# The last rotary product of each chunk moved one chunk later in VectorE's order, with three buffers for first products and three for roots

## The chip, the cores and the metric

One Trainium2 chip, all 8 cores. Each core runs the same program on one batch element (the batch is 8). The time is the device time of the slowest core in microseconds, a median over runs.

## What is computed

One transformer layer over x of 4096 positions and 1024 channels per core, cut to what matters here:

```
h = rms_norm(x, g_mix);  proj = h @ w_in            # pool part u (512), then q, k, v (8 heads of 64)
q = rope(rms_norm(q, q_norm_g));  k = rope(rms_norm(k, k_norm_g))
attn = moba_attention(q, k, v)                      # own block of 256 plus the top 3 of the earlier ones
x = x + concat(pool_mixer(u), attn) @ w_out
x = x + cross_attention(rms_norm(x, g_xattn), rms_norm(mem, g_mem))   # 4 heads of 256, 256 memory positions
x = x + (silu(conv3(h @ w_up)[gate]) * conv3(h @ w_up)[value]) @ w_down   # h = rms_norm(x, g_ffn)
```

The change concerns `rope(rms_norm(.))` of q and k. For a chunk of 128 channels (two heads) by 512 positions, the kernel computes (X * g * cos + rot(X * g) * sin) * r, where r is the inverse root of the mean square over each head.

## The kernel before, in words

Everything is held transposed: channels on the 128 partitions, positions along the free axis. The 4096 positions are cut into 8 tiles of T = 512. The loop over i runs from -1 to 7, and each turn has two stages. `middle(i)` finishes tile i's mixer (output projection, residual add, norm, the whole cross-attention) and at the same time projects q, k and v of tile a = i + 1. `stretch(i)` does tile a's self-attention interleaved with tile i's feed-forward. "Tile i" below is the turn i. For i = -1 (the first stage) the middle prepares the memory's keys and values instead of the cross-attention, for i = 7 there is no tile ahead.

Five programs, one per engine (SP, GpSimd, TensorE, ScalarE, VectorE), each with its own order written out by hand, are joined by semaphores that count up. The middle is so ordered in all of them. Each `dma_start` of weights sits in GpSimd's queue: `refill(key)` loads the weight slab five places ahead into a ring of five slots (L465), waiting until TensorE has used the slot and until an earlier store from it is through. While a slab is used for the first time, which is up to and including tile 0, it also stores it as bfloat16 for the later tiles (`kept_d`, L471).

The steps of a chunk n of tile a (n = 0 to 3 are keys, 4 to 7 queries, two heads each):

- TensorE `qk_project(a, n)`: 8 matmuls (L594) into bank 4 + n % 2. `qk_squares` (L659) sums the squares over each head, `qk_rotate` (L665) applies the rotation matrix. It has one bank, so the rotation n waits for `t2(n-1)`.
- ScalarE `qk(a, n)`: squares and a scaled copy of the projection (L1029, L1030). `qk_root(a, n)`: the inverse root r into R2s by Ln and Exp (L981, L983).
- VectorE `t1(a, n)` (L1280): first product, projection times gain times cos, into T1s; it frees the projection's bank. `t2(a, n)` (L1285): the rotated times sin, into T2s.
- GpSimd `rope_add(a, n)` (L479): T1s += T2s. It stands in GpSimd's queue between the refills; add(7) stands behind the refill that waits for TensorE's fourth group of values.
- VectorE `fin(a, n)`: last product, T1s times R2s, written as two halves, for keys into KN (L1298) and for queries into QTA (L1302). It waits for the add and for the root.

Between them VectorE computes the normed input HT of tile i in 8 chunks (`norm`, L1264, from XT and the root R_N, all in SBUF), which TensorE's first cross-attention head needs chunk by chunk (`xq_project`, L719: for its first half each matmul k waits for HT chunk k, then 8 more for its second half). `xqd(hd)` (L1336) multiplies the cross-attention's query head by its root, which is ScalarE's `xq_root(hd)`. Only from `xod` on (L1345) does VectorE go back to the cross-attention's result. TensorE's order from the normed input on is, for hd = 0 to 3: xq_project(hd), rotate(hd+2), squares(hd+3), qk_project(hd+4), xq_squares(hd); then scores and rotate(6), values(0), values(1), squares(7) and so on (`values`, L674). values(0) and values(1) use the banks that t1(6) and t1(7) free.

VectorE's order in `middle` before: t1(0), HT 0-1, t1(1), t2(0), HT 2-3, fin(0), t1(2), HT 4-7, t2(1), fin(1), t1(3), t2(2), fin(2), then for hd = 0 to 3: xqd(hd), t1(hd+4), t2(hd+3), fin(hd+3); then t2(7), fin(7), xod(0) and so on.

T1s, T2s and R2s have two buffers each. `t1(n)` and `qk_root(n)` therefore wait for `fin(n-2)`. R_1 holds the root of the mixer's norm; it is written and used in `stretch` (for the first two tiles at the head of the middle). ACC is GpSimd's running sum of squares for that norm, filled by `square(a, c)` in `stretch`.

Of the kernel before, what the change touches and what calls it, by code (L numbers as in the profile page):

```python
# [11 lines left out]
ALU = mybir.AluOpType  # L12
# [15 lines left out]
V_GMIX, V_GX, V_GMEM, V_GFFN, V_PSC, V_QG, V_KG, V_XQG, V_XKG, V_CW, V_CB, NV = 0, 8, 16, 24, 32, 36, 37, 38, 40, 42, 174, 218  # L28
# [135 lines left out]
def build_program():  # L164
# [29 lines left out]
    def sb(name, shape, dt):  # L194
        return nc.alloc_sbuf_tensor(name, list(shape), dt)
# [15 lines left out]
    R_1 = sb("R_1", [P, T], F32)  # L211
    SQX = sb("SQX", [P, 2, T], BF16)
    ACC = sb("ACC", [P, T], F32)
# [18 lines left out]
    def f32(at, n):  # L232
        return SCR[:, at:at + n]

    def bf(at, n):
        return SCR[:, at:at + n // 2].bitcast(BF16)
# [16 lines left out]
    R2x = [f32(4096 + 512 * j, 512) for j in range(2)]  # L253
    RDEN = f32(5120, 512)
    MTF = f32(0, 2048).rearrange("p (c t) -> p c t", c=8)
    T1s = [f32(5632 + 512 * j, 512) for j in range(2)]
    T2s = [f32(6656 + 512 * j, 512) for j in range(2)]
    R2s = [f32(7680 + 512 * j, 512) for j in range(2)]
    XSB = bf(8704, 1024).rearrange("p (s t) -> p s t", s=2)
    G_ = f32(9216, 128)  # L260
    M8 = f32(9344, 64)
# [1 line left out]
    COS, SIN = f32(9408, 512), f32(9920, 512)  # L263
# [11 lines left out]
    PSB = [DD[k // 2][:, (k % 2) * 512:(k % 2 + 1) * 512] for k in range(8)]  # L275
    B_O, B_ROT, B_SQ = 4, 6, 7

    def vcol(c):
        return VEC[:, c:c + 1]

    def sem(name):
        return es.enter_context(nc.semaphore(name))
# [17 lines left out]
    a_sm, a_rm, a_s1, a_rn1, a_sa, a_r2, a_xsb, a_v, a_bias, a_pt = (  # L300
        sem(n) for n in ("a_sm", "a_rm", "a_s1", "a_rn1", "a_sa", "a_r2", "a_xsb", "a_v", "a_bias", "a_pt"))
# [3 lines left out]
    v_init, v_mh, v_mk, v_mv, v_ht1, v_t1, v_t2, v_fin, v_km, v_g, v_bb, v_pl, v_end, v_mix, a_end = (  # L305
        sem(n) for n in ("v_init", "v_mh", "v_mk", "v_mv", "v_ht1", "v_t1", "v_t2", "v_fin", "v_km", "v_g", "v_bb",
                         "v_pl", "v_end", "v_mix", "a_end"))
# [3 lines left out]
    g_add, g_sum, g_mul, g_sq, g_own = (sem(n) for n in ("g_add", "g_sum", "g_mul", "g_sq", "g_own"))  # L311
# [19 lines left out]
    for i in range(-1, NT):  # L331
        a = i + 1
# [112 lines left out]
    def pool_program(pool):  # L445
# [3 lines left out]
        def own(ins):  # L449

            ins.then_inc(g_own, 1)
            own_n[0] += 1

        def own_wait():
            pool.wait_ge(g_own, own_n[0])
# [20 lines left out]

        def rope_add(a, n):
            pool.wait_ge(v_t2, 8 * a + n + 1)
            pool.tensor_tensor(T1s[n % 2], T1s[n % 2], T2s[n % 2], op=ALU.add).then_inc(g_add, 1)  # L479

        def middle(i):
            a, main, ahead = i + 1, i >= 0, i + 1 < NT
# [52 lines left out]
        def square(a, c):  # L535

            pool.wait_ge(ld_xs[c % 4], 16 * ((16 * (a - 1) + c) // 4 + 1))
            x = XS[:, c % 4, :]
            if c == 0:
                pool.tensor_tensor(ACC[:], x, x, op=ALU.mult).then_inc(g_sq, 1)  # L540
                return
            own(pool.tensor_tensor(x, x, x, op=ALU.mult))
            own_wait()
            pool.wait_ge(g_sq, 8 * (a - 1) + c)
            if c < 7:
                pool.tensor_tensor(ACC[:], ACC[:], x, op=ALU.add).then_inc(g_sq, 1)
                return
            if a >= 2:
                pool.wait_ge(pe_sx, 8 * (a - 1))
            else:  # L550
                pool.wait_ge(pe_s1, 8)
            pool.tensor_tensor(SQX[:, 0, :], ACC[:], x, op=ALU.add).then_inc(g_sq, 1)
# [8 lines left out]
        for i in range(-1, NT):  # L561
            a = i + 1
# [412 lines left out]
    def act_program(act):  # L975
# [3 lines left out]
        def inverse_root(dst, acc, mean_of, done, count):  # L979

            act.activation(dst, acc, AF.Ln, bias=VEPS, scale=1.0 / mean_of).then_inc(done, 1)  # L981
            act.wait_ge(done, count + 1)
            act.activation(dst, dst, AF.Exp, scale=-0.5).then_inc(done, 1)  # L983
# [47 lines left out]

        def qk_root(a, n):
            act.wait_ge(pe_sa, 8 * a + n + 1)
            if n >= 2:
                act.wait_ge(v_fin, 8 * a + n - 1)
            inverse_root(R2s[n % 2], PSB[B_SQ], 64.0, a_r2, 16 * a + 2 * n)

        def values(a, g):
            act.wait_ge(pe_v, 8 * a + g + 1)
# [165 lines left out]
    def dve_program(dve):  # L1205
# [54 lines left out]
        def norm(i, which, chunks):  # L1260
            for c in chunks:
                if c == 0:
                    dve.wait_ge(a_rn, 4 * i + 2 * which + 2)
                dve.scalar_tensor_tensor(HT[:, c, :], XT[:, c, :], vcol((V_GFFN if which else V_GX) + c), R_N[:],  # L1264
                                         op0=ALU.mult, op1=ALU.mult).then_inc(v_ht, 1)

        def add(i, which, oc):
            if which == 0:
                dve.wait_ge(ld_x[oc], 16 * (i + 1))
            dve.wait_ge(pe_xw if which else pe_wo, 8 * i + oc + 1)  # L1270
            dve.tensor_tensor(XT[:, oc, :], PSB[oc % 3], XT[:, oc, :], op=ALU.add).then_inc(v_xadd, 1)  # L1271

        def t1(a, n):
            if n == 0:
                dve.wait_ge(ld_cos, 16 * (a + 1))
                dve.wait_ge(ld_sin, 16 * (a + 1))
            dve.wait_ge(a_xsb, 8 * a + n + 1)
            if n >= 2:
                dve.wait_ge(v_fin, 8 * a + n - 1)
            dve.scalar_tensor_tensor(T1s[n % 2], PSB[4 + n % 2], vcol(V_KG if n < 4 else V_QG), COS, op0=ALU.mult,  # L1280
                                     op1=ALU.mult).then_inc(v_t1, 1)

        def t2(a, n):
            dve.wait_ge(pe_rot, 8 * a + n + 1)
            dve.tensor_tensor(T2s[n % 2], PSB[B_ROT], SIN, op=ALU.mult).then_inc(v_t2, 1)  # L1285

        def fin(a, n):
            T1, R2 = T1s[n % 2], R2s[n % 2]
            dve.wait_ge(g_add, 8 * a + n + 1)
            dve.wait_ge(a_r2, 16 * a + 2 * n + 2)  # L1290
            if n == 0 and a:
                dve.wait_ge(st_k, 64 * a)
            if n == 4 and a:
                dve.wait_ge(pe_s, UNIT0[a])
            for par in range(2):
                if n < 4:
                    x, z = 256 * par, 256 * par + 256
                    last = dve.scalar_tensor_tensor(KN[:, n, x:z], T1[:, x:z], 1.0, R2[:, x:z], op0=ALU.mult, op1=ALU.mult,  # L1298
                                                    accum_out=KMF[:, n, par:par + 1])
                else:  # L1300
                    h, lo, hi = 2 * (n % 4) + par, 64 * par, 64 * par + 64
                    last = dve.tensor_tensor(QTA[0:64, h, :], T1[lo:hi, :], R2[lo:hi, :], op=ALU.mult)  # L1302
            last.then_inc(v_fin, 1)
# [43 lines left out]
        def middle(i):  # L1347
            a, main, ahead = i + 1, i >= 0, i + 1 < NT
            for c in range(KC):
                if ahead and a < 2:  # L1350
                    first_norm(a, c)
                if main:
                    add(i, 0, c)
            if not ahead:
                norm(i, 0, range(8))
                for hd in range(4):
                    xqd(i, hd)
                for hd in range(4):
                    xod(i, hd)
                for oc in range(8):  # L1360
                    add(i, 1, oc)
                norm(i, 1, range(8))
                return
            if not main:
                memory_norm()
            t1(a, 0)
            if main:
                norm(i, 0, (0, 1))
            t1(a, 1)
            t2(a, 0)  # L1370
            if main:
                norm(i, 0, (2, 3))
            fin(a, 0)
            t1(a, 2)
            if main:
                norm(i, 0, (4, 5, 6, 7))
            t2(a, 1)
            fin(a, 1)
            t1(a, 3)
            t2(a, 2)  # L1380
            fin(a, 2)
            for hd in range(4):
                if main:
                    xqd(i, hd)
                else:
                    memory_keys(hd)
                t1(a, hd + 4)
                t2(a, hd + 3)
                fin(a, hd + 3)
                if hd == 0:  # L1390
                    key_means(a)
            t2(a, 7)
            fin(a, 7)
            if not main:
                memory_values()
            if main:
                for hd in range(4):
                    xod(i, hd)
                for oc in range(8):
                    add(i, 1, oc)  # L1400
                    if a >= 2 and oc in (0, 1, 3, 4):
                        masks(a, (0, 1, 3, 4).index(oc))
                norm(i, 1, range(8))
# [190 lines left out]
```

## Time and profile before

| what | value |
|---|---|
| median of 3 runs | 2602.97 us (2601.15 to 2777.96) |
| profiled execution, whole | 2607.97 us |
| its span on the slowest core (1) | 2606.9 us (cores: 2588.0 to 2606.9) |
| mean granted TensorE clock, core 1 | 0.955 |
| instructions of core 1 | 39870 |
| moved by DMA | 348.82 MB, mean 134 GB/s |

The profiled execution lies 5.0 us above the median. In the rows a line number is the kernel's; times are microseconds from the span's start, "mean ns" and the durations of one line (min, median, max) are nanoseconds. In a timeline row, what stands in brackets is how long the engine stood idle ahead of the row and whose work ended that. "x4" means four instructions merged into one row, from the start of the first to the end of the last. SCR is one scratch tile that holds T1s, T2s, R2s, COS, XQ and others; dd is PSUM.

### The profile page before, as it was taken

The page shows a single profiled execution, that of the slowest core. Times are in us where ns is not written, and L with a number is a line of the kernel's source. Part 1 is how long each engine was busy: PE and PEld are TensorE (multiplying, and loading weights), DVE is VectorE, ACT ScalarE, POOL GpSimd, SP SyncE. Part 2 cuts the span into 40 slices and gives each one's busy share as a digit, 9 for nine tenths or more (in the row PEclk, how much of TensorE's full clock was granted, in tenths as well). Part 3 has the DMA queues.
Part 4 walks back from the last instruction along what each step waited for, and adds up shares of the span by engine and source line. Part 5 has one row for each costly group of instructions (what it writes and reads, how often), then busy time and mean ns, then how long its engine had stood idle before and what let it go on. Part 6 is the DMA issues. An engine that isn't in the chain of part 4 may idle for free.

```text
span 2606.9 us, 39870 instructions; the slowest of 8 cores (2588.0 to 2606.9 us)
## 1 busy us (share of the span) xinstructions
PE 2268.7 (87%) x10815; PEld 1024.8 (39%) x10815; DVE 1494.3 (57%) x2661; ACT 1445.8 (55%) x2498; POOL 855.3 (33%) x1081
## 2 busy tenths in 40 slices
PE   4658877788899889988999989999899998999799
PEld 1423333343344434443444434444344443444233
DVE  4455676266765677465764556545565455562384
ACT  3326444166545666366763667646777367783452
POOL 2343463224532254123532144222342223221042
PEclk9879989899999999999999999999999999999999
DMA  7847788833456333643345424454233542226234
GB/s 144 164 124 166 166 188 189 224 126 104 119 149 190 98 117 98 211 133 103 102 142 179 120 90 116 126 174 125 87 108 117 177 117 83 81 77 190 74 122 138
DMA packets 118628, 348.82 MB, mean 134 GB/s; under 512 B 15728, under 2 KB 21616, under 8 KB 117872
## 3 DMA queue, kind: packets, MB, share of 16 engines
q0 software_dynamic: 70496, 254.87, 35.7%
q1 hardware_dynamic: 47920, 91.39, 12.5%
q8 instruction: 100, 1.64, 0.3%
q14 instruction: 112, 0.92, 0.1%
HBM read 329.99 MB, written 48.76 MB: 145 GB/s over the span
## 4 chain that ended last, share of the span: by engine, by line
PE 58%; DVE 12%; issue 10%; DMA 7%; ACT 6%; POOL 5%; DVEq 0%; ACTq 0%; SPq 0%; POOLq 0%
PE dd L594 22%; PE dd L948 10%; PE dd L907 6%; PE dd L887 6%; DMA kept_d<-WR 5%; PE dd L719 4%; DVE SCR L1436 2%; DVE SCR L1494 2%; PE dd L771 2%; PE dd L674 2%; POOL SCR L529 2%; ACT PT L1170 2%; PE dd L892 1%; POOL SCR L577 1%; DVE SCR L1478 1%
## 5 line engine op out<-in xcount | busy, mean ns | idle before, releaser
L594 PE MATMUL dd<-HT,WR 128*128 128x512 bf16 (+1 forms) x3648 | 917.7, 389 | 81.7 <-DVE SCR L1441 68.5
L465 POOL DMA_DIRECT2D WR<-kept_d x448 | 249.6, 557 | 1003.8 <-PE dd L594 391.8
L594 PEld LDWEIGHTS dd<-HT,WR 128*128 128x128 bf16 x3648 | 356.2, 100 | 529.2 <-issue 165.0
L1170 ACT ACTIVATE PT<-dd 128x1024 bf16<-128x1024 f32 (+4 forms) x472 | 384.6, 827 | 175.3 <-PE dd L894 94.3
L1436 DVE SCALAR_TENSOR_TENSOR SCR<-dd,VEC,SCR 128x511 f32<-128x511 f32 x352 | 263.0, 747 | 264.4 <-ACT ZZ L1191 263.4
L577 POOL TENSOR_TENSOR SCR<-SCR 128x512 f32<-128x512 f32 x176 | 225.0, 1278 | 373.7 <-DVE SCR L1441 336.4
L948 PE MATMUL dd<-SCR,WR 128*128 128x512 bf16 x1408 | 328.8, 384 | 19.8 <-DMA WR<-w_dn 17.0
L1190 ACT ACTIVATE SCR<-dd,VEC 128x512 f32<-128x512 f32 x352 | 274.2, 780 | 111.7 <-PE dd L594 107.5
L887 PE MATMUL dd<-QTA,KR 80*128 80x512 bf16 x896 | 272.7, 387 | 52.0 <-ACT PT L1170 30.6
L1439 DVE SCALAR_TENSOR_TENSOR SCR<-dd,VEC,SCR 128x510 f32<-128x510 f32 x352 | 263.5, 749 | 38.2 <-DVE SCR L1436 1.8
L1017 ACT ACTIVATE SCR<-XT 128x512 bf16<-128x512 f32 x128 | 80.8, 631 | 307.8 <-DVE XT L1271 297.6
L1196 ACT ACTIVATE SCR<-SCR 128x512 f32<-128x512 f32 x176 | 111.1, 631 | 201.1 <-DVE SCR L1478 200.1
L1170 ACT ACTIVATE SCR<-dd 128x1024 bf16<-128x1024 f32 (+4 forms) x232 | 180.0, 776 | 70.4 <-PE dd L894 38.8
L948 PEld LDWEIGHTS dd<-SCR,WR 128*128 128x128 bf16 x1408 | 137.4, 98 | 188.4 <-issue 33.1
L907 PE MATMUL dd<-PT,VA 128*128 128x512 bf16 x628 | 191.0, 385 | 5.5 <-DVE SCR L1489 5.3
L1271 DVE TENSOR_TENSOR XT<-dd,XT 128x512 f32<-128x512 f32 x128 | 88.5, 691 | 131.5 <-PE dd L594 72.3
L719 PE MATMUL dd<-HT,WR 128*128 128x512 bf16 x512 | 137.4, 413 | 22.8 <-DVE HT L1264 21.3
L887 PEld LDWEIGHTS dd<-QTA,KR 80*128 80x128 bf16 x896 | 85.0, 99 | 173.9 <-issue 88.9
L1430 DVE TENSOR_TENSOR OST<-dd,XT 128x512 f32<-128x512 f32 x64 | 44.2, 690 | 183.5 <-PE dd L948 168.5
L1478 DVE SCALAR_TENSOR_TENSOR SCR<-SCR 128x512 bf16<-128x512 f32 x176 | 121.6, 691 | 8.9 <-POOL SCR L577 6.7
L771 PE MATMUL dd<-SCR,WR 128*128 128x512 bf16 x512 | 120.9, 379 | 4.8 <-DVE SCR L1345 4.8
L594 PE MATMUL dd<-MIX,WR 128*128 128x512 bf16 x512 | 120.5, 384 | 2.7 <-DMA WR<-kept_d 2.7
(137 smaller groups left out, 2807.2 us busy)
## 6 DMA issues: line engine op xcount, KB each, us to landing
WR<-kept_d POOLq DMA_DIRECT2D x252, 512.0 KB, 4.2
WR<-kept_d POOLq DMA_DIRECT2D x112, 352.0 KB, 4.1
XS<-xT SPq DMA_DIRECT2D x112, 256.0 KB, 5.0
WR<-kept_d POOLq DMA_DIRECT2D x84, 256.0 KB, 3.2
kept_d<-WR POOLq DMA_DIRECT2D x36, 512.0 KB, 8.7
XT<-xT SPq DMA_DIRECT2D x64, 256.0 KB, 6.2
yT<-OST SPq DMA_DIRECT2D x64, 256.0 KB, 6.0
WR<-w_up POOLq DMA_DIRECT2D x22, 512.0 KB, 8.9
```

The costliest lines, as they stand in the source:

```text
L465: pool.dma_start(out=w_slot(n), in_=loads[n][0]).then_inc(ld_w[n % SLOTS], 16)
L577: pool.tensor_tensor(VL[m % 2], GA[m % 2], VL[m % 2], op=ALU.mult).then_inc(g_mul, 1)
L594: mm = pe.matmul(PSB[bank][:, 0:cols], wt[:, k, cc * 128:(cc + 1) * 128], src[:, k, 0:cols], start=(k == 0), stop=(k == KC - 1))
L719: mm = pe.matmul(PSB[2 * (hd % 2) + dc], wt[:, k, dc * 128:(dc + 1) * 128], HT[:, k, :], start=(k == 0), stop=(k == KC - 1))
L771: mm = pe.matmul(PSB[oc % 3], wt[:, k, (oc % 2) * 128:(oc % 2 + 1) * 128], XO[:, k, :], start=(k == 0), stop=(k == KC - 1))
L887: mm = pe.matmul(sd[:, e * T:(e + 1) * T], KR[0:80, h % 2, (kt + e) * 128:(kt + e + 1) * 128], QTA[0:80, h, :], start=True, stop=True)
L907: mm = pe.matmul(PSB[B_O], values_and_ones(kt + e, h), PT3[m % 3][:, e * T:(e + 1) * T], start=(kt + e == 0), stop=False)
L948: mm = pe.matmul(PSB[bank], wt[:, k % 11, :], ACTT[:, k, :], start=(k == 0), stop=(k == NC - 1))
L1170: act.activation(PT3[m % 3][:, q0:end], DD[m % 2][:, q0:end], AF.Exp, scale=0.125).then_inc(a_pt, 1)
L1190: act.activation(dst, pp, AF.Identity, bias=vcol(V_CB + ch), scale=vcol(V_CW + ch * 3 + 2))
L1436: own(dve.scalar_tensor_tensor(A[:, 1:T], pp[:, 0:T - 1], vcol(V_CW + ch * 3 + 1), A[:, 1:T], op0=ALU.mult, op1=ALU.add))
L1439: own(dve.scalar_tensor_tensor(A[:, 2:T], pp[:, 0:T - 2], vcol(V_CW + ch * 3), A[:, 2:T], op0=ALU.mult, op1=ALU.add))
```

## The change

VectorE's `fin(n)` moves one chunk later, behind t2(n+1): the new order is t1(0), HT 0-1, t1(1), t2(0), HT 2-3, t1(2), fin(0), HT 4-5, t2(1), HT 6-7, t1(3), fin(1), t2(2), then for hd = 0 to 3: xqd(hd), t1(hd+4), t2(hd+3), fin(hd+2); then t2(7), fin(6), fin(7). The key means come at hd = 1 instead of 0. T1s gets ACC as its third buffer and R2s gets R_1; `t1(n)` and `qk_root(n)` wait for fin(n-3), and GpSimd's first square of a tile waits for the eight `fin` of the tile before, since it writes ACC.

```diff
-    T1s = [f32(5632 + 512 * j, 512) for j in range(2)]
+    T1s = [f32(5632, 512), f32(6144, 512), ACC[:]]
     T2s = [f32(6656 + 512 * j, 512) for j in range(2)]
-    R2s = [f32(7680 + 512 * j, 512) for j in range(2)]
+    R2s = [f32(7680, 512), f32(8192, 512), R_1[:]]
...
         def rope_add(a, n):
             pool.wait_ge(v_t2, 8 * a + n + 1)
-            pool.tensor_tensor(T1s[n % 2], T1s[n % 2], T2s[n % 2], op=ALU.add).then_inc(g_add, 1)
+            pool.tensor_tensor(T1s[n % 3], T1s[n % 3], T2s[n % 2], op=ALU.add).then_inc(g_add, 1)
...
             if c == 0:
+                pool.wait_ge(v_fin, 8 * a)
                 pool.tensor_tensor(ACC[:], x, x, op=ALU.mult).then_inc(g_sq, 1)
...
         def qk_root(a, n):
             act.wait_ge(pe_sa, 8 * a + n + 1)
-            if n >= 2:
-                act.wait_ge(v_fin, 8 * a + n - 1)
-            inverse_root(R2s[n % 2], PSB[B_SQ], 64.0, a_r2, 16 * a + 2 * n)
+            if n >= 3:
+                act.wait_ge(v_fin, 8 * a + n - 2)
+            inverse_root(R2s[n % 3], PSB[B_SQ], 64.0, a_r2, 16 * a + 2 * n)
...
             dve.wait_ge(a_xsb, 8 * a + n + 1)
-            if n >= 2:
-                dve.wait_ge(v_fin, 8 * a + n - 1)
-            dve.scalar_tensor_tensor(T1s[n % 2], PSB[4 + n % 2], vcol(V_KG if n < 4 else V_QG), COS, op0=ALU.mult,
+            if n >= 3:
+                dve.wait_ge(v_fin, 8 * a + n - 2)
+            dve.scalar_tensor_tensor(T1s[n % 3], PSB[4 + n % 2], vcol(V_KG if n < 4 else V_QG), COS, op0=ALU.mult,
                                      op1=ALU.mult).then_inc(v_t1, 1)
...
         def fin(a, n):
-            T1, R2 = T1s[n % 2], R2s[n % 2]
+            T1, R2 = T1s[n % 3], R2s[n % 3]
...
             t2(a, 0)
             if main:
                 norm(i, 0, (2, 3))
+            t1(a, 2)
             fin(a, 0)
-            t1(a, 2)
-            if main:
-                norm(i, 0, (4, 5, 6, 7))
+            if main:
+                norm(i, 0, (4, 5))
             t2(a, 1)
+            if main:
+                norm(i, 0, (6, 7))
+            t1(a, 3)
             fin(a, 1)
-            t1(a, 3)
             t2(a, 2)
-            fin(a, 2)
             for hd in range(4):
                 if main:
                     xqd(i, hd)
...
                 t1(a, hd + 4)
                 t2(a, hd + 3)
-                fin(a, hd + 3)
-                if hd == 0:
+                fin(a, hd + 2)
+                if hd == 1:
                     key_means(a)
             t2(a, 7)
+            fin(a, 6)
             fin(a, 7)
```

## Rows read from the trace of the kernel before

**Rows 1.** Part 1 of the page, core 1.
```profile
PE 2268.7 (87%) x10815; PEld 1024.8 (39%) x10815; DVE 1494.3 (57%) x2661; ACT 1445.8 (55%) x2498; POOL 855.3 (33%) x1081
```

**Rows 2.** Waits, whole span: waiter <- releaser, us in total, times, longest.
```profile
DVE QTA L1302 <- POOL SCR L479: 75.7, 32, 5.1
...
DVE SCR L1298 <- POOL SCR L479: 50.8, 27, 4.9
...
PE dd L674 <- DVE SCR L1280: 27.9, 8, 6.7
...
PE dd L719 <- DVE HT L1264: 21.3, 17, 3.8
```

**Rows 3.** Timeline of TensorE, tile 4: start us, us, engine line op.
```profile
1419.45 0.38 PE L719 MATMUL dd<-HT,WR 128*128 128x512 bf16 x1 [1.84 <-DVE HT L1264]
...
1420.78 4.08 PE L719 MATMUL dd<-HT,WR 128*128 128x512 bf16 x10 [0.29 <-DVE HT L1264]
1424.69 0.38 PE L665 MATMUL dd<-SCR,CB 128*128 128x512 bf16 x1
...
1430.73 0.38 PE L665 MATMUL dd<-SCR,CB 128*128 128x512 bf16 x1
...
1450.15 1.03 PE L674 MATMUL dd<-WR,HT 128*128 128x256 bf16 x8 [2.62 <-DVE SCR L1280]
```

**Rows 4.** Timeline of VectorE, tile 4.
```profile
1414.67 2.42 DVE L1264 SCALAR_TENSOR_TENSOR HT<-XT,VEC,R_N 128x512 bf16<-128x512 f32 x2
...
1418.56 2.73 DVE L1264 SCALAR_TENSOR_TENSOR HT<-XT,VEC,R_N 128x512 bf16<-128x512 f32 x4
1421.21 0.68 DVE L1285 TENSOR_TENSOR SCR<-dd,SCR 128x512 f32<-128x512 f32 x1
...
1447.93 1.41 DVE L1336 SCALAR_TENSOR_TENSOR SCR<-dd,VEC,SCR 128x512 bf16<-128x512 f32 x2 [0.41 <-ACT SCR L983]
...
1458.48 1.38 DVE L1302 TENSOR_TENSOR QTA<-SCR 64x512 bf16<-64x512 f32 x2 [4.19 <-POOL SCR L479]
```

**Rows 5.** Timeline of GpSimd, tile 4.
```profile
1414.91 1.64 POOL L479 TENSOR_TENSOR SCR<-SCR 128x512 f32<-128x512 f32 x1 [0.22 <-DVE SCR L1285]
```

**Rows 6.** Timeline, tile 5: VectorE's HT pair, then GpSimd's add.
```profile
1736.69 1.41 DVE L1264 SCALAR_TENSOR_TENSOR HT<-XT,VEC,R_N 128x512 bf16<-128x512 f32 x2
...
1738.04 1.28 POOL L479 TENSOR_TENSOR SCR<-SCR 128x512 f32<-128x512 f32 x1
```

**Rows 7.** Lines 1264 and 1280: duration ns min/median/max, first and last start.
```profile
L1264 DVE SCALAR_TENSOR_TENSOR HT<-XT,VEC,R_N x128: 743/747/1764, 199.6 to 2478.8; 128x512 bf16<-128x512 f32 x128
...
L1280 DVE SCALAR_TENSOR_TENSOR SCR<-dd,VEC,SCR x64: 739/744/752, 46.0 to 2110.2; 128x512 f32<-128x512 f32 x64
```

**Rows 8.** Windows, TensorE, tiles 3 and 4: us, busy, PEclk, DMA share, GB/s.
```profile
1115.30:1119.10 3.80, 3.80 (x10) 0.50 0.02 7
1421.40:1423.40 2.00, 1.96 (x5) 0.50 0.00 0
```

**Rows 9.** Timeline, tile 0: VectorE (two), ScalarE's root, TensorE.
```profile
205.83 0.42 DVE L1298 SCALAR_TENSOR_TENSOR SCR<-SCR 128x256 bf16<-128x256 f32 x1 [2.27 <-POOL SCR L479]
...
238.53 1.38 DVE L1302 TENSOR_TENSOR QTA<-SCR 64x512 bf16<-64x512 f32 x2 [3.26 <-POOL SCR L479]
...
236.03 0.63 ACT L983 ACTIVATE SCR<-SCR 128x512 f32<-128x512 f32 x1
...
242.16 1.87 PE L674 MATMUL dd<-WR,HT 128*128 128x256 bf16 x8 [5.47 <-DVE SCR L1280]
```

**Rows 10.** First stage: TensorE's timeline, then the chain that ended last.
```profile
89.16 1.87 PE L674 MATMUL dd<-WR,HT 128*128 128x256 bf16 x8 [6.72 <-DVE SCR L1280]
...
74.86 7.06 DMA kept_d<-WR
...
101.26 10.06 DMA WR<-w_u
```

**Rows 11.** Timeline of VectorE, tile 6.
```profile
2117.78 1.38 DVE L1302 TENSOR_TENSOR QTA<-SCR 64x512 bf16<-64x512 f32 x2 [2.51 <-POOL SCR L479]
```

## The prediction

> **What bounds the kernel now.** I first read the busy shares of the page [rows 1]: TensorE is busy 2268.7 of 2606.9 us, VectorE only 1494.3. So a change of VectorE's order can win only where TensorE stands still for VectorE. The waits say how much that is [rows 2]. VectorE stands in `fin` (lines 1298 and 1302) 50.8 + 75.7 = 126.5 us for GpSimd's add; that is what the change goes at. But TensorE's own waits in this stage are small: 27.9 us for `t1` (line 1280, in `values`) and 21.3 us for the normed input HT (line 1264, in `xq_project`). These 49 us are all there is to win or to enlarge.
>
> Then I read one stage engine by engine, tile 4. TensorE [rows 3] gets through HT chunks 0 to 3, waits 1.84 us for chunk 4 and 0.29 for each next one. From the rotation at 1424.69 it doesn't stop: the next one comes at 1430.73, a period of 6.04 us for 28 matmuls (16 of xq, 8 of qk, a rotation, three for squares), 0.216 each. At 1450.15 it has waited 2.62 us for `t1(7)`. VectorE in the same stage [rows 4]: `fin(5)` first waited for its add, yet `xqd(3)` behind it still waited 0.41 us, for ScalarE's root. So even without the wait in `fin`, `xqd(3)`, `t1(7)` behind it, and TensorE's 2.62 us stay where they are. In the steady part VectorE's waits are slack.
>
> **The change, part by part.**
>
> *The four middle chunks (hd 0 to 3), tiles 1 to 6.* Each `fin` moves one chunk back, so its add is long done. Nothing is removed from TensorE's path: 0, or 0.1 us per tile where the root isn't last. Cover: if TensorE's dense row were shorter than VectorE's chunk, the `fin` wait would count. VectorE's chunk afterwards is xqd 1.41 + t1 0.74 + t2 0.68 + fin 1.38 (durations of [rows 4, 7]), 4.2 us.
>
> *A collision that the old order avoided.* Until now VectorE stood idle while GpSimd added, except once per tile: `add(0)` runs beside HT chunks 2 and 3. There the pair took 2.42 us and the add 1.64 [rows 4, 5]; in tile 5, where the add started at 1738.04 and the pair ended at 1738.10, the pair took 1.41 and the add 1.28 [rows 6]. So an HT product beside an add loses 1.0 us, and the add 0.4. Over the whole run the longest HT product is 1764 ns against a median of 747, while `t1`, which reads PSUM and one SBUF tile, never exceeds 752 [rows 7]. I take it that VectorE's operations with both inputs in SBUF (HT, `fin`) stop while GpSimd adds, and those with one in PSUM (t1, t2, xqd) don't.
> The Trainium skill ("SBUF — State Buffer", section Who interferes with whom) says that a VectorE instruction with two SBUF inputs and a GpSimd instruction that reads SBUF exclude each other, the second to start being fully blocked until the first is through. By that rule the trace agrees: 1.0 us is what is left of the add when the second HT product comes. The rule speaks against this change, which starts every `fin`, and HT chunk 6, next to a fresh add; without it the sum below would be 7 us lower.
>
> For the chunks this makes VectorE's 4.2 us into 5.2 (the add takes the gap between the two halves of `fin`), still under 6.04: hidden.
>
> *The front: HT chunks 4 to 7.* Before: fin(0), t1(2), HT 4,5,6,7, t2(1). After: t1(2), fin(0), HT 4,5, t2(1), HT 6,7. Chunk 4 comes at the same time, since the same two steps stand ahead of it. Chunks 6 and 7 come 0.68 later (t2 [rows 4]). And t2(1) now releases add(1) at HT 6: by the case of add(0), HT 7 ends another 1.0 later. TensorE needs chunk 7 before the last eight products of its second half, with nothing else in its order to do: 0.7 + 1.0 = 1.7 us per tile. Lower bound 0.7 (no collision), upper 2.7 (both products held up).
>
> *The clock.* After the waits on HT, TensorE runs at 0.50 of full speed, 1.2 GHz (1421.4 to 1423.4; in tile 3 1115.3 to 1119.1, so to the end of xq's first head) [rows 8], and the dense row behind is at full speed. Chunk 7's product and the eight after it take 9 x 0.43 (twice 0.216) = 3.9 us at half speed, 9 x 0.216 = 1.9 at full. Tile 4 had them in 3.25: from 1421.44, one HT product (a quarter of 2.73, [rows 4]) behind chunk 6 at 1420.78, to 1424.69 [rows 3]. With 1.7 us more of waiting ahead they may all be slow: +0.6 in a tile like 4, nothing in one like 3. I take 0.4; bounds -1.3 (all at full speed) and +0.6.
>
> *Tile 5 and tile 0.* There `fin(0)` itself waited (in tile 5 from the pair's end at 1738.10 past the add's at 1739.32 [rows 6]; in tile 0 2.27 us [rows 9]), and t1(2) now goes into that wait: -0.7 each.
>
> *Tile 0, its end.* Here weights are stored for later tiles, and GpSimd's queue holds the adds up. `fin(5)` waited 3.26 us, `xqd(3)` went right behind its end at 239.9, and TensorE stood 5.47 us for t1(7). ScalarE's root was done at 236.66 [rows 9]. With `fin(5)` behind it, xqd(3) starts at 236.76: -3.2 us. Late next is that root, so the wait falls to about 2.3, as in the other tiles.
>
> *The first stage (tile -1).* TensorE waited 6.72 us for t1(7), for the same reason. This goes too, but behind it stands a chain of DMAs that no `fin` feeds: stores from 74.86 (7.06 us) on, each holding GpSimd's next load, then the load of w_u at 101.26, 10.06 us long, and u's projection waits for it to land at 111.3 [rows 10]. I cost it 0; bounds -6.7 and +1.
>
> *fin(6), fin(7).* `fin(7)` waited for a GpSimd add queued behind a weight load that TensorE's values release, 4.19 us in tile 4 [rows 4]: unchanged, and `fin(6)` fits into the wait. Where the wait was only 2.51 (tile 6 [rows 11]; two more like it) they touch: +0.3 in three tiles.
>
> *Buffers and waits.* Third buffers are ACC and R_1, both dead in this stage. `t1` and `qk_root` wait for fin(n-3), which stands in VectorE's order where fin(n-2) stood: no gain, no loss. GpSimd's new wait at the first square is for eight `fin` of the stage ahead, over before the stretch starts; behind it in that queue stand weight loads, and they aren't held. SP's queue stores the four keys about one chunk (6.04 us) later and sends the key loads and the next tile's loads behind them, all of it for the stretch, for which the rest of the middle is left. All 0; if that cover were gone, one chunk.
>
> **The sum.** Tiles 1, 2, 3, 4, 6: 5 x (1.7 + 0.4) = 10.5. Tile 5: 2.1 - 0.7 = 1.4. Tile 0: 2.1 - 0.7 - 3.2 = -1.8. Ends: 3 x 0.3 = 0.9. First stage 0. Together +11.0 us. The profiled execution took 2607.97, which would give 2619.0; it lies 5.0 above the median of the runs, 2602.97, which gives 2614.0. I forecast 2614.
>
> **The rivals.**
> 1. *The queue is what counts, 2597 us.* The 6.72 of the first stage come through, and HT 7 suffers only t2's 0.7. Then -6.7 - 3.2 - 1.4 + 7 x 0.7 = -6.4, from 2603: 2597. For it: the share of waits that goes is large, 126.5 us. Against it: w_u's landing, and the 1.0 us that rows 4 and 6 differ by.
> 2. *Hidden, 2603 us.* HT 7 comes late, but a later wait (for t1(7), for the roots, for a DMA) takes the 1.7 us up. Against it: that wait hangs on TensorE's own eighth projection, which shifts with it.
> 3. *VectorE becomes the bound, slower, 2628 us.* If each half of `fin` is held up by 1.0, not one of them, VectorE's chunk takes 6.2 us, and from 6.04 on TensorE waits in every chunk. With some 0.5 us (0.2 and ScalarE's root behind it) for each of four chunks in seven tiles: 14 on top of 2614. For it: HT and `fin` both read two SBUF tiles. Against it: `fin`'s first half starts before the add is released.
> 4. *The change does less than it says*, because a `fin` still finds its add undone: then the wait stays in `fin`, and HT's delay stands, 2614 again.
>
> **How the numbers follow.** Forecast (with 4) 0.57, rival 1 0.2, rival 2 0.13, rival 3 0.1. The forecast alone spans +1 (11.0 less 7 x 1.0 for the collision and 7 x 0.4 for the clock) to +18 (11.0 and 7 x 1.0, both products held up), so 2604 to 2621. The 8 in 10 have to reach further on both sides: down to rival 1, since the first stage's 6.7 is the largest single unknown, and up to just under rival 3: 2597 to 2627. About 2%, 52 us, is what a measurement of this kernel can tell from no change; no case reaches it: faster 0.01, within 0.98, slower 0.01.
>
> **What the new profile would show.** Right: VectorE's waits in `fin` for the add fall from 126.5 us to under 40; `fin` halves or HT products of 1.7 us appear by the dozen; TensorE's waits for HT grow from 21 to about 33 us; the period stays 6.04; its waits for t1 fall from 27.9 to about 18, with u's projection still at 111 us. Wrong: HT 7 without a long product beside the add; a shorter period; u's projection at 105 us; or waits of TensorE for t2 or xqd in the middle chunks.

## The result, and the profile after

The median of the changed kernel is 2614.1 us (2612.0 to 2617.0, five runs), against 2603.8 for the kernel before: ratio 1.004, 95% interval 1.0026 to 1.0054. It is 0.4% slower, well within 2%. The forecast was 2614.

The slowest of eight cores is a noisy number, so I also use a steadier one. Each run lists the span of each core; the mean over its eight cores, averaged over the runs, is 2606.1 us after (5 runs) and 2595.5 before (23 runs beside the first four experiments): +10.6, with a standard error below 1. It is called the eight-core mean below; an experiment's is given as the difference to the runs of the kernel before beside it (2595.5, then 2596.7 from the fifth and 2599.2 from the ninth on). A run in which a core's granted clock was under 0.949 is left out of it; the ratios leave out fewer, so each of the first five experiments has one run in the ratio that isn't in the mean (with it, -9.1 would be -7.7 and -20.2 would be -17.7), and the plain medians of the last two kernels (2730.1 and 2589.6 us) say little. The changed kernel did not run beside the experiments, and the mean of the kernel before moved by up to 3.7 us between them (2595.5 to 2599.2), so a difference between two of these differences can be off by some us more than its standard error. The profiled execution of the changed kernel took 2617.0 us, its slowest core (6) 2616.0; its own eight-core mean is 2604.5, that of the one before 2599.6. So this pair of profiles shows only 4.9 of the 10.6.

First the waits of the changed kernel, whole span, core 6. Every line number in this region is one higher than before.

```profile
DVE SCR L1337 <- ACT SCR L984: 74.7, 32, 5.9
...
PE dd L720 <- DVE HT L1265: 32.1, 29, 3.8
...
DVE QTA L1303 <- POOL SCR L479: 24.4, 10, 6.1
...
DVE SCR L1299 <- POOL SCR L479: 9.3, 4, 5.6
...
PE dd L675 <- DVE SCR L1281: 18.8, 8, 2.9
```

`fin` waits for the add 24.4 us with queries and 9.3 with keys, 33.7 against 126.5 [rows 2]. VectorE mostly waits one step later instead, in `xqd` for ScalarE's root: 74.7 us. TensorE's waits are the ones that count: for t1 27.9 became 18.8, for HT 21.3 became 32.1.

VectorE at the front of tile 4, where [rows 4] showed four HT products in 2.73 us:

```profile
1422.47 0.74 DVE L1281 SCALAR_TENSOR_TENSOR ACC<-dd,VEC,SCR 128x512 f32<-128x512 f32 x1
...
1423.82 1.40 DVE L1265 SCALAR_TENSOR_TENSOR HT<-XT,VEC,R_N 128x512 bf16<-128x512 f32 x2
1425.14 0.68 DVE L1286 TENSOR_TENSOR SCR<-dd,SCR 128x512 f32<-128x512 f32 x1
1425.74 2.40 DVE L1265 SCALAR_TENSOR_TENSOR HT<-XT,VEC,R_N 128x512 bf16<-128x512 f32 x2
```

GpSimd's add(1), released by that t2:

```profile
1425.98 1.62 POOL L479 TENSOR_TENSOR SCR<-SCR 128x512 f32<-128x512 f32 x1 [3.24 <-DVE SCR L1286]
```

And TensorE, which answers to [rows 3]:

```profile
1424.70 0.38 PE L720 MATMUL dd<-HT,WR 128*128 128x512 bf16 x1 [1.59 <-DVE HT L1265]
1425.37 0.38 PE L720 MATMUL dd<-HT,WR 128*128 128x512 bf16 x1 [0.29 <-DVE HT L1265]
1426.63 0.59 PE L720 MATMUL dd<-HT,WR 128*128 128x512 bf16 x1 [0.88 <-DVE HT L1265]
1428.29 4.00 PE L720 MATMUL dd<-HT,WR 128*128 128x512 bf16 x9 [1.08 <-DVE HT L1265]
1432.09 0.63 PE L666 MATMUL dd<-SCR,CB 128*128 128x512 bf16 x1
```

Read the brackets downwards. TensorE waits 1.59 us for chunk 4 (before 1.84) and 0.29 for chunk 5, as it did; chunk 6 has t2 ahead of it (0.88), and chunk 7 has the add beside it (1.08). From chunk 4's product to the rotation it takes 7.39 us, where it took 5.24.

Behind it, in VectorE's steady chunks of tile 4:

```profile
1449.60 1.41 DVE L1337 SCALAR_TENSOR_TENSOR SCR<-dd,VEC,SCR 128x512 bf16<-128x512 f32 x2 [1.18 <-ACT SCR L984]
...
1452.18 2.35 DVE L1303 TENSOR_TENSOR QTA<-SCR 64x512 bf16<-64x512 f32 x2
1455.63 1.41 DVE L1337 SCALAR_TENSOR_TENSOR SCR<-dd,VEC,SCR 128x512 bf16<-128x512 f32 x2 [1.10 <-ACT SCR L984]
```

The pair in `fin` takes 2.35 us instead of 1.38: one half is held up, not both. On this core that is so in 26 of the 64 `fin` pairs, four in each of tiles 1 to 6, and in no pair are both halves held. The chunk ends at 1454.53, 4.93 us after it began, and VectorE still waits 1.10 for the root. TensorE's period stays 6.04, in these rows:

```profile
1438.44 0.38 PE L666 MATMUL dd<-SCR,CB 128*128 128x512 bf16 x1
...
1444.48 0.38 PE L666 MATMUL dd<-SCR,CB 128*128 128x512 bf16 x1
```

Tile 0's wait for t1(7) [rows 9], and the first stage's with what follows it [rows 10], TensorE:

```profile
242.46 1.03 PE L675 MATMUL dd<-WR,HT 128*128 128x256 bf16 x8 [2.61 <-DVE SCR L1281]
...
82.78 1.03 PE L675 MATMUL dd<-WR,HT 128*128 128x256 bf16 x8 [0.26 <-DVE SCR L1281]
...
113.35 1.87 PE L595 MATMUL dd<-HT,WR 128*128 128x512 bf16 x4 [2.52 <-DMA WR<-w_u]
```

5.47 became 2.61, and 6.72 became 0.26. But u's projection still waits for w_u, and starts no earlier than the 111.3 us of before.

Where the time went, from the starts of the rotations (L665, now L666) and of the output projections, summed over tiles where several are named, as means over cores 1, 3, 5 and 7 of the two profiles. "Output product" is the first matmul of the cross-attention's output projection (L771, now L772):

| stretch | before | after | difference |
|---|---|---|---|
| first stage, rotation 0 to 7 | 43.0 | 36.0 | -7.0 |
| start until tile 0's output projection | 174.5 | 175.5 | +1.0 |
| tile 0, rotation 0 to 2 (the front) | 14.0 | 15.4 | +1.4 |
| tile 0, rotation 5 to output product | 28.9 | 24.0 | -5.0 |
| tiles 1 to 6, rotation 0 to 2 | 80.8 | 90.3 | +9.5 |
| tiles 1 to 6, rotation 5 to output product | 143.7 | 141.5 | -2.2 |
| all the rest together | | | +1.1 |
| end of TensorE's last matmul | 2594.4 | 2600.2 | +5.8 |

(The first row lies inside the second and isn't added.)

### The profile page after: what moved, and what is told of

The parts are those of the page before. It is cut to its first block, busy times and chain, and to the rows that moved or that the text cites. A ratio compares the mean times of both kernels' runs of the same rounds, so it can differ in the third digit from the quotient of the medians.

```text
span 2616.0 us, 39861 instructions; the slowest of 8 cores (2595.2 to 2616.0 us)
## 1 busy us (share of the span) xinstructions
PE 2269.8 (87%) x10815; PEld 1024.9 (39%) x10815; DVE 1524.5 (58%) x2661; ACT 1441.1 (55%) x2498; POOL 862.8 (33%) x1081
## 4 chain that ended last, share of the span: by engine, by line
PE 57%; DVE 13%; issue 10%; DMA 7%; ACT 6%; POOL 6%; DVEq 0%; ACTq 0%; SPq 0%; POOLq 0%
PE dd L595 21%; PE dd L949 10%; PE dd L908 6%; PE dd L888 6%; DMA kept_d<-WR 5%; PE dd L720 5%; DVE SCR L1439 3%; PE dd L772 2%; DVE SCR L1497 2%; POOL SCR L578 2%; POOL SCR L529 2%; ACT PT L1171 2%; PE dd L893 1%; PE dd L675 1%; DVE SCR L1442 1%
## 5 line engine op out<-in xcount | busy, mean ns | idle before, releaser
L949 PE MATMUL dd<-SCR,WR 128*128 128x512 bf16 x1408 | 327.6, 383 | 18.8 <-DMA WR<-w_dn 16.0
L720 PE MATMUL dd<-HT,WR 128*128 128x512 bf16 x512 | 138.3, 416 | 32.6 <-DVE HT L1265 32.1
L772 PE MATMUL dd<-SCR,WR 128*128 128x512 bf16 x512 | 120.9, 379 | 4.5 <-DVE SCR L1346 4.5
```

The source lines that it names most:

```text
L720: mm = pe.matmul(PSB[2 * (hd % 2) + dc], wt[:, k, dc * 128:(dc + 1) * 128], HT[:, k, :], start=(k == 0), stop=(k == KC - 1))
L772: mm = pe.matmul(PSB[oc % 3], wt[:, k, (oc % 2) * 128:(oc % 2 + 1) * 128], XO[:, k, :], start=(k == 0), stop=(k == KC - 1))
L949: mm = pe.matmul(PSB[bank], wt[:, k % 11, :], ACTT[:, k, :], start=(k == 0), stop=(k == NC - 1))
```

## The experiments

Theory A is that of the prediction: all of the loss sits at the front, where t2(1) and a colliding add delay HT chunks 6 and 7. Its rival B puts the loss into the deferral itself, into the held-up halves of `fin` or the waits and buffers that came with it. Diffs are against the changed kernel unless another is named.

**HT chunks 4 to 7 together again.**

```diff
-                norm(i, 0, (4, 5))
+                norm(i, 0, (4, 5, 6, 7))
             t2(a, 1)
-            if main:
-                norm(i, 0, (6, 7))
```

> The changed kernel with one thing put back: HT chunks 4 to 7 stand together again, t2(1) behind them; every fin is still one chunk later and there are three buffers. Theory A (the loss is made at the front, by t2(1) and add(1) between HT 5 and HT 7): from rotation 0 to rotation 2 tiles 1 to 6 fall back from 15.1 to about 13.3 us, the waits of TensorE for HT from 32 to about 21, and the time by 10 to 11 us to 2603. Theory B (the loss comes from the deferral itself, every fin now beside an add, later key stores): the time stays at 2612 to 2614, whatever the front does.

Measured: 2597.5 us, 0.998 [0.996, 0.9999], eight-core mean -9.1. TensorE's waits for HT are 19.6 us, in tile 4 all gaps behind chunk 4's are 0.28 or 0.29 again:

```profile
1410.79 0.38 PE L720 MATMUL dd<-HT,WR 128*128 128x512 bf16 x1 [1.58 <-DVE HT L1265]
1411.45 0.38 PE L720 MATMUL dd<-HT,WR 128*128 128x512 bf16 x1 [0.28 <-DVE HT L1265]
1412.12 0.38 PE L720 MATMUL dd<-HT,WR 128*128 128x512 bf16 x1 [0.29 <-DVE HT L1265]
1412.78 3.63 PE L720 MATMUL dd<-HT,WR 128*128 128x512 bf16 x9 [0.29 <-DVE HT L1265]
```

B falls. And A's number was 6 too high: without its front, the deferral doesn't come out even, it wins 9 us. So t2 and add between the HT chunks cost not 14.7 but 19.7 (from -9.1 to +10.6). By the ratios of the slowest core, 0.998 here and 1.004 for the changed kernel, the loss is nearer 16 and the gain nearer 5, with an interval from 0 to 10 on the gain: that the deferral alone gains is clear, how much is less so.

**add(1) held until all of HT is made.** In GpSimd's queue:

```diff
             if ahead:
+                if main:
+                    pool.wait_ge(v_ht, 16 * i + 8)
                 rope_add(a, 1)
```

> The changed kernel with its order on VectorE, but GpSimd's add(1) waits until HT chunk 7 is written, so that no add runs beside HT 6 and 7. Theory A (of the 1.7 us per tile 0.7 is t2's own length and 1.0 the collision of HT 7 with the add): no HT product of 1.7 us beside add(1) any more, HT 7 one us earlier, front segment 15.1 to about 14 us, time 2614 to about 2606. Rival A2 (HT 7 is late because of the order alone, and the long product is no cost): front and time stay, 2614.

Measured: 2608.0 us, 1.0011 [0.9998, 1.0023], eight-core mean +4.7: 5.9 less than the changed kernel, 0.85 in each of seven tiles. VectorE's second pair is back at 1.41 with t2 still ahead of it:

```profile
1415.35 1.41 DVE L1267 SCALAR_TENSOR_TENSOR HT<-XT,VEC,R_N 128x512 bf16<-128x512 f32 x2
1416.67 0.68 DVE L1288 TENSOR_TENSOR SCR<-dd,SCR 128x512 f32<-128x512 f32 x1
1417.27 1.41 DVE L1267 SCALAR_TENSOR_TENSOR HT<-XT,VEC,R_N 128x512 bf16<-128x512 f32 x2
```

The collision is shown. By the runs it costs 0.85 us a tile; in the profiles TensorE goes from chunk 4's product to chunk 7's in 2.59 us with the add held and in 3.59 without, so 1.00, the forecast's size.

**Only t2(1) between the HT chunks, all else as before.** Against the kernel before:

```diff
-                norm(i, 0, (4, 5, 6, 7))
+                norm(i, 0, (4, 5))
             t2(a, 1)
+            if main:
+                norm(i, 0, (6, 7))
             fin(a, 1)
```

> The kernel before, two buffers, every fin at its old place but fin(1) which follows HT 7, with t2(1) put between HT 5 and HT 6. Theory A: the whole loss of the front without the gains elsewhere: front segment of tiles 1 to 6 from 13.3 to about 15, time 2604 + 7 x 1.6 = 2615, and TensorE's waits for t1 stay at 25 to 28 us. Theory B (the loss comes with the deferral): no change from before, 2604.

Measured: 2618.9 us, 1.006 [1.0039, 1.0081], eight-core mean +15.2. Two buffers and no deferral, and yet the same gaps (0.88, then 1.09) and HT waits of 33.5 us:

```profile
1421.17 0.58 PE L719 MATMUL dd<-HT,WR 128*128 128x512 bf16 x1 [0.88 <-DVE HT L1264]
1422.84 4.00 PE L719 MATMUL dd<-HT,WR 128*128 128x512 bf16 x9 [1.09 <-DVE HT L1264]
```

This one small swap makes the whole loss, and more.

**Three buffers alone.** The order of before, with the third buffers, the looser waits of t1 and `qk_root`, and GpSimd's added wait.

```diff
-            t1(a, 2)
             fin(a, 0)
+            t1(a, 2)
...
-                fin(a, hd + 2)
+                fin(a, hd + 3)
```

> VectorE's order of before with the three buffers, ACC and R_1 among them, the looser waits, and GpSimd's added wait. Theory A: no cost and no gain in any of it, 2604, TensorE's waits for HT 21 and for t1 about 25 to 28 us (xqd(3) still stands behind fin(5) in tile 0 and the first stage). Rival (buffers or the added wait cost something): 2606 or more.

Measured: 2607.6 us, 1.0013 [1.0002, 1.0024], eight-core mean +3.0: a small loss where A expected none, the size that the rival named. Its profile has the low clock described in the last section in 21 of 36 stages, where before had 13; at 1.7 us a stage that is 2.3 us per core. But its fronts of tiles 1 to 6 are 3.2 us shorter in sum, so this doesn't account for the loss, and the cause stays open.

**HT chunks 2 to 7 in one row.** If the front is what counts, put all of HT first:

```diff
-                norm(i, 0, (2, 3))
+                norm(i, 0, (2, 3, 4, 5, 6, 7))
             t1(a, 2)
-            fin(a, 0)
-            if main:
-                norm(i, 0, (4, 5))
             t2(a, 1)
-            if main:
-                norm(i, 0, (6, 7))
+            fin(a, 0)
```

> The changed kernel (deferred fin, three buffers) with all of HT 2 to 7 in one row, and t1(2), t2(1), fin(0), t1(3), fin(1) behind it. Theory A (TensorE's time from rotation 0 to rotation 2 is set by when the last HT chunk is written): against e1_ht_whole (2597.5) t1(2) and fin(0), 1.5 us, leave the way of HT 4, and the front of tiles 1 to 6 falls from 12.6 to about 11, the time to 2597.5 - 7 x 1.5 = 2587. Rival (what is won in the front comes back as a longer wait for t1(7) or a lower clock behind it): front 11, but the time stays at 2594 to 2598.

Measured: 2586.8 us, 0.9937 [0.9913, 0.9961], eight-core mean -20.2. The front of tiles 1 to 6 is 10.3 us, from 13.5 before and 15.0 after. TensorE in tile 4:

```profile
1404.73 0.38 PE L720 MATMUL dd<-HT,WR 128*128 128x512 bf16 x1 [0.24 <-DVE HT L1265]
...
1406.71 2.10 PE L720 MATMUL dd<-HT,WR 128*128 128x512 bf16 x9 [0.28 <-DVE HT L1265]
1408.65 0.38 PE L666 MATMUL dd<-SCR,CB 128*128 128x512 bf16 x1
```

The wait for chunk 4 falls from 1.59 to 0.24, and the nine products that took 4.00 us take 2.10, at full speed: of the roughly 4.7 us that a front wins against the changed kernel, 1.9 is the clock.

**The same, and add(0) held until HT is made** (`pool.wait_ge(v_ht, 16 * i + 8)` ahead of `rope_add(a, 0)`).

> e5_ht_first, and GpSimd's add(0) waits until HT 7 is written. Theory A with the collision: the pair HT 2, 3 no longer loses its 1.0 us to add(0) in tiles 1 to 6 (no HT product above 0.8 us any more), the front shortens by another 1.0 in each: 2587 - 6 = 2581. Rival (the long product costs nothing, or holding the add holds GpSimd's weight loads and costs as much): no faster than e5_ht_first.

Measured: 2585.3 us, 0.992 [0.9905, 0.9935], eight-core mean -20.0: no gain over the one ahead. The longest HT product is now 753 ns:

```profile
L1267 DVE SCALAR_TENSOR_TENSOR HT<-XT,VEC,R_N x128: 739/745/753, 197.3 to 2455.4; 128x512 bf16<-128x512 f32 x128
```

So every long HT product was an add's doing. The front is another 1.0 us shorter, but TensorE then waits for ScalarE in the next chunk (period 6.76 from 1405.32 to 1412.08):

```profile
1408.19 0.59 PE L733 MATMUL dd<-SQX,CB 128*128 128x512 bf16 x2 [0.56 <-ACT SCR L984]
```

That takes 0.7 per tile back. Beside it, tiles 1 to 6 lose 1.7 in sum ahead of rotation 0 and 2.9 in their stretches against the kernel ahead, which no experiment took apart. My 2581 was wrong: I hadn't asked what was late next.

**HT first with the buffers and `fin` places of before.**

```diff
             if main:
-                norm(i, 0, (2, 3))
+                norm(i, 0, (2, 3, 4, 5, 6, 7))
             fin(a, 0)
             t1(a, 2)
-            if main:
-                norm(i, 0, (4, 5, 6, 7))
             t2(a, 1)
```

> The kernel before (two buffers, fin in its chunk) with HT 2 to 7 in one row. Theory A: the front's gain of 1.5 us in seven tiles without what the deferral gives in tile 0 (its wait for t1(7) stays at some 5 us): 2604 - 10 = 2594, so 5 to 7 us over e5_ht_first. Rival (the deferral is worth nothing, its gain in tile 0 is lost in the feed-forward's chain of stores): the same as e5_ht_first within 2 us.

Measured: 2596.9 us, 0.9967 [0.9954, 0.998], eight-core mean -8.9, where I expected 2594 and a deferral worth 5 to 7 us. So deferral, with its buffers, is worth 11.3 us (20.2 less 8.9, standard error near 2; 7.8 by the ratios) once HT is out of its way; from the first experiment it was 9.1. The waits for HT are 12.5 against 12.4 us, those for t1 27.1 against 20.5.

**The first stage alone in its old order** (for i = -1, `fin` where it stood before).

```diff
+            else:
+                fin(a, 0)
+                t1(a, 2)
+                t2(a, 1)
+                fin(a, 1)
+                t1(a, 3)
+                t2(a, 2)
+                fin(a, 2)
...
-                fin(a, hd + 2)
+                fin(a, hd + 2 if main else hd + 3)
```

> The changed kernel, but the first stage (i = -1) in VectorE's order of before. My theory (the 7 us that rotation 7 of the first stage comes earlier are swallowed by the load of w_u behind it): rotations 0 to 7 take 43 us again instead of 36 and tile 0 starts at the same time, total 2614 as the changed kernel. Rival (part of it came through): 2616 to 2621.

Measured: 2616.7 us, 1.0035 [1.0022, 1.0048], eight-core mean +9.4, beside +10.6 for the changed kernel. The plain median lies in the rival's range; the ratio, times the 2604.6 us that the kernel before took on average beside it, gives 2613.8, which doesn't. Its rotations 0 to 7 of the first stage take 43.0 us again, and tile 0's output projection starts at 174.8, against 175.5 in the changed kernel: the 7 us were worth nothing.

**Work for TensorE in its wait for t1(7).** Squares(7) and the next cross scores, which need neither, go ahead of values(1). Against the HT-first kernel:

```diff
                 values(a, 0, wt)
+                if main:
+                    qk_squares(a, 7, main)
+                    cross_scores(i, 1)
                 values(a, 1, wt)
-                qk_squares(a, 7, main)
-            if main:
+                if not main:
+                    qk_squares(a, 7, main)
+            elif main:
                 cross_scores(i, 1)
```

> e5_ht_first (2586.8) with TensorE's order changed in the middle of tiles 0 to 6: squares(7) and cross_scores(1), 5 matmuls, stand between values(0) and values(1) instead of behind it, so they run in the 2.6 us in which TensorE waits for t1(7). Theory C (in the traces so far the stretch from rotation 6 to the output product takes 20.0 us in some stages and 21.7 in others, the second where this wait is followed by a stretch at the lower clock): the wait of TensorE for t1 falls from 20 to about 13 us, fewer stages show 21.7, and the time falls by 7 x 0.9 plus what the clock gives back, to 2574 to 2581. Rival (the moved matmuls wait for ScalarE in their turn, or fin(7) behind them sets the end anyway): 2585 to 2588.

Measured: ratio 0.9863 [0.9836, 0.9889] and an eight-core mean -36.0, from three runs (2568.4, 2572.6, 2575.5 us). That is some 16 us below the kernel ahead, more than the forecast, and at or just under its range. The waits for t1 fell to 1.2 us in seven (I expected 13), and one for ScalarE has come:

```profile
PE dd L720 <- DVE HT L1269: 12.4, 30, 3.8
...
PE dd L739 <- ACT PT L1077: 10.3, 8, 1.8
```

**The same with add(0) held.**

> The same change of TensorE's order on e6_ht_first_add_held (2585.3). Theory C: as much as in e9, to 2573 to 2580. If holding the add back is worth its 1.0 us per tile, but was hidden in e6 behind the next wait (TensorE's squares of xq, 0.7 us per tile longer) and the clock, it stays within 3 us of e9.

Measured: ratio 0.9846 [0.9827, 0.9866], eight-core mean -38.8, lowest 2566.3 us. That is 1.5% against before; against the kernel ahead of it the intervals overlap, and the 2.8 us between them are within the 3 us of the forecast.

## Why the prediction came out, and where it didn't

The front can be read in three pieces from the starts of TensorE's products: from HT chunk 0 to chunk 4, from chunk 4 to chunk 7, and from chunk 7 to rotation 2, which is nine products. Us per tile, mean of tiles 1 to 6 on cores 1, 3, 5 and 7 of one profile each:

| kernel | chunk 0 to 4 | chunk 4 to 7 | chunk 7 to rotation 2 |
|---|---|---|---|
| before | 3.08 | 1.99 | 3.44 |
| changed | 2.74 | 3.59 | 3.73 |
| HT 4 to 7 together again | 2.74 | 1.99 | 2.93 |
| add(1) held | 2.73 | 2.59 | 3.42 |
| only t2(1) between | 3.08 | 3.59 | 3.76 |
| three buffers alone | 2.84 | 1.99 | 3.12 |
| HT 2 to 7 in one row | 1.43 | 1.99 | 1.94 |

One more row of the kernel before, VectorE in tile 4, where `fin(0)` starts:

```profile
1417.01 0.41 DVE L1298 SCALAR_TENSOR_TENSOR SCR<-SCR 128x256 bf16<-128x256 f32 x1
```

- *The deferral removes nothing from TensorE's dense row: right.* The `fin` waits fell to 33.7 us (forecast under 40), the period stayed 6.04, and VectorE waits in `xqd` for the root instead.
- *Chunk 7 late by t2 and by a collision: mechanism and size are shown*, from both sides: by taking the swap out of the changed kernel and by putting it alone into the one before. The second column gives 0.60 for t2 (forecast 0.7) and 1.00 for the collision (forecast 1.0). The waits for HT are 32.1 (forecast 33).
- *The clock behind chunk 7: in the sum, but too small.* I had 0.4 per tile. Against the kernel before the third column grows by 0.3, but against the changed kernel without the swap by 0.8: at full speed the nine products take 1.94 us, and with the swap they take 3.73, close to the 3.84 that nine take at half speed. So the swap costs 2.4 us per front in tiles 1 to 6, and 1.8 in tile 0: 16.2 us, where I had 14.7. The profiles show 6.8 us of it back between rotation 5 and the output product, where the low clock of the last section comes less often. The 15.2 of the third experiment lies near the forecast; the 19.7 by the eight-core mean is more than the profiles locate.
- *The deferral's own gain was too small.* I had -0.7 twice, -3.2 and +0.9, so -3.7. It is -9.1 by the first experiment's eight-core mean and -11.3 by the seventh's (5 and 8 by the ratios). The profiles show three terms that the sum had too small or not at all:
  - *Tile 0's end* fell by 5.0 instead of 3.2. The wait for t1(7) went from 5.0 us on average over these cores to 2.6; the clock fits the rest: between rotation 5 and the output product the granted clock was 0.88 before and 1.00 on three of the four cores after, and the eight products behind the wait took 1.87 us [rows 9] and now 1.03.
  - *Chunk 4 does not come at the same time*, as I had assumed with "no gain, no loss" for the looser waits. In tile 5 it comes 0.85 us earlier (forecast 0.7), in the other tiles some 0.2. t1(2) used to wait for the `fin(0)` just ahead of it: the two took 1.55 us in tile 4, from the row above (1417.01) to HT 4 at 1418.56 [rows 4], and now take 1.35 (1422.47 to 1423.82 in the changed kernel's rows). The buffers alone, with the old order and the looser wait, bring chunk 4 forward as well (2.84), so it is the wait.
  - *The clock at the front.* With the swap taken out, chunk 7 to rotation 2 falls from 3.44 to 2.93. With chunk 4's share that makes the 4.9 us by which the fronts of tiles 1 to 6 shrank in sum, where I had 0.7, for tile 5 alone.
- *fin(6), fin(7)*: +0.3 in three tiles was forecast. From rotation 6 to the output product the changed kernel takes 0.3 us more in tile 1, on five of six cores (20.3 instead of 20.0, or 22.0 instead of 21.7), and nothing more in tiles 2 to 6. That the stretch from rotation 5 on shortened by 2.2 all the same is the low clock of the last section, which on these four cores came in 7 of 24 stages before and in 1 after.
- So +11.0 against +10.6 measured is in part luck: the loss and the gain were both sized too small, and the errors cancel. How far apart they are depends on the measure, 20 against 9 by the eight-core mean and 16 against 5 by the slowest core, where I had 14.7 and 3.7.
- *The first stage worth 0: right.* The eighth experiment shows it, and u's projection still waits for w_u's landing.
- *Tile 0's wait "to about 2.3"*: 2.61, the root being late next as forecast.
- *Rival 1 (2597)* fails with its first stage, though 2597 is where the kernel lands once HT is whole. *Rival 2 (hidden)* is refuted by the third experiment. *Rival 3 (VectorE the bound)*: at most one half of each `fin` is held up, 4.93 us a chunk under 6.04. *Rival 4*: a few `fin` still wait, 33.7 us, for nothing on TensorE's path in the steady chunks.
- Not explained: +2.1 in the stretches of tiles 1 to 6 and -1.9 in tile 0's (no experiment touched them), and the 3.0 of the buffers alone.

## What to carry to other kernels

Moving a consumer behind the next step is cheap and here worth 5 to 11 us by the measure and the kernel around it, but the reordering that comes with it must not put anything ahead of what the bounding engine waits for: one 0.7 us operation among the HT chunks, with the add that it released, cost more than the deferral won. Before you defer, ask which chain the bounding engine stands still for, and put that one first; then ask what is late next, and what the bounding engine's clock does behind each wait that you shorten or lengthen: here that was the term most often missing. Where the slowest of eight cores scatters by 5 us, compare the mean over the cores, and price two opposing terms by an experiment each: a right sum doesn't show that they are.

## What the runs showed that I hadn't expected

After the same 2.6 us wait for t1(7), TensorE's clock sometimes falls and sometimes doesn't. Windows of TensorE in the kernel before, core 1: from rotation 6 to rotation 7, then the next 7 us, first in tile 2, then in tile 4 (columns: us, busy, granted clock, DMA share, GB/s).

```profile
845.42:851.24 5.82, 3.20 (x23) 1.00 1.02 356
851.24:858.24 7.00, 6.49 (x47) 1.00 0.25 83
1446.27:1452.73 6.46, 3.84 (x23) 0.90 1.02 295
1452.73:1459.73 7.00, 7.00 (x45) 0.85 0.43 145
```

The work is the same; the mean clock is 1.00 in tile 2, and 0.90 and 0.85 in tile 4, where part of the time is at the lower level. From rotation 6 to the output product such a stage takes some 21.7 us instead of 20.0. Over 36 stages (tiles 1 to 6, six cores) the long form came 13 times before, 3 after, 23 with HT whole, 27 with HT first, and not once where the wait was filled (19.3 to 19.7). The other two cores lack some records. HT first wins 18.8 us at the fronts of tiles 1 to 6 and gives 5.1 back between rotation 5 and the output product. But the buffers alone, with nearly the old fronts, had the long form 21 times, so an earlier front is not the only thing that brings it on, and what decides was not found.

The second is the form of the collision. Of two VectorE operations in a row with both inputs in SBUF, the one that runs when GpSimd's add comes is finished and the add goes in between: pairs of 2.35 to 2.42 us instead of 1.38 to 1.41, and the add 1.62 instead of 1.26. `t1`, with one input in PSUM, never took over 752 ns. The Trainium skill ("SBUF — State Buffer", section Who interferes with whom) has the two exclude each other, the later one blocked until the first is through, and the trace agrees.
